# Splitting the output projections' operands inside the block before them, with one weight stream and four interleaved chunks behind the second norm

### What is the reference?

```python
S, D = 256, 2048                                   # one sequence, batch 1
def first_block(x, ...):
    hn = rms_norm(x, pre_norm_g)
    q, kv6, gates, z_a, feat_b, z_b = jnp.split(hn @ w_in, [...], axis=-1)
    o_a = nsa_mixer(q, *jnp.split(kv6, 6, axis=-1), gates, ...)     # sparse attention, 8 heads
    o_b = rwkv7_mixer(feat_b, ...)                                  # recurrent mixer, 16 heads
    mix = jnp.concatenate([o_a * jax.nn.silu(z_a), o_b * jax.nn.silu(z_b)], axis=-1)
    return x + rms_norm(mix @ w_out, post_norm_g)

def _diff_attention(h, w_in, ...):                                  # 16 heads
    q, k, v, g = jnp.split(h @ w_in, 4, axis=-1)
    ...
    return (o.reshape(B, S, 2048) * jax.nn.silu(g)) @ w_out

def _gla(h, w_in, ...):                                             # gated linear attention, 4 heads
    q, k, v, g, lr = jnp.split(h @ w_in, [...], axis=-1)
    ...
    return (o * jax.nn.silu(g)) @ w_out

def second_block(x, ...):
    x = x + _diff_attention(_rmsnorm(x, norm_g[0]), ...)
    return x + _gla(_rmsnorm(x, norm_g[1]), ...)

def reference(x, ...):
    return second_block(first_block(x, ...), ...)
```

### What was edited?

1. The operand of an output projection is no longer split at the start of that projection's block into `xt`. ACT and DVE split it during the gates' chunks of the input projection before it (`split_high`, `split_low`), two or four tiles at a time, into free tiles of `proj`; the low half replaces the product itself.
2. The weight stream runs across blocks: `side` goes on with the next projection's pieces, and each block also runs the first chunk (four pieces) of the output projection that follows.
3. Behind the second norm the first four chunks of input projection 2 are interleaved: the first quarter of the contraction for all four, then the second, and so on, in four PSUM banks. TensorE waits for each operand tile by itself. DVE scales `yg` pair by pair, where GpSimd did three quarters of it.
4. In the third layer the high and low halves for input projection 3 are made while output projection 2 runs, and the mixer's first stage comes 18 slots later. The last projection's transposes are spread over its chunks.

```diff
@@ -25,7 +25,7 @@
 D = 2048
 KT = D // P
 PIECES = 4
-LATE = PIECES + 2
+HEAD, LATE = 4, 10
 KP = KT // PIECES
 NEG = -1e30
...
-    def __init__(self, k, chunks, by_act, ready=None, xt=None):
-        self.k, self.chunks, self.ready, self.xt = k, chunks, ready, xt
+    def __init__(self, k, chunks, by_act, head=0):
+        self.k, self.chunks, self.following, self.head = k, chunks, None, head
         self.p0, self.c0 = k.pieces, k.chunks
         self.n = PIECES * len(chunks)
         self.loaded = 0
...
+        self.order = [(c, q) for q in range(PIECES) for c in range(head)]
+        self.order += [(c, q) for c in range(head, len(chunks)) for q in range(PIECES)]
+        self.last = [self.order.index((c, PIECES - 1)) for c in range(len(chunks))]
         self.starts, at = [], 0
         for c in chunks:
             a, d = k.evacs[-1]
             k.evacs.append((a + by_act(c), d + (not by_act(c))))
-            per = KP * (c["width"] // P if c["kind"] == "T" else NT)
-            for _ in range(PIECES):
-                self.starts.append(at)
-                at += per
+        for c, _ in self.order:
+            self.starts.append(at)
+            at += KP * (chunks[c]["width"] // P if chunks[c]["kind"] == "T" else NT)
         self.slots = at
 
+    def end(self, c):
+        return self.starts[self.last[c] + 1] if self.last[c] + 1 < self.n else self.slots
+
+    def reads(self, ready, high, low):
+        self.ready, self.high, self.low = ready, high, low
+
+    def width(self, i):
+        return self.chunks[self.order[i][0]]["width"]
...
     def bank(self, c):
-        return self.k.ps[:, G_BANK + (self.c0 + c) % 2, :]
+        return self.k.ps[:, c if 2 <= c < self.head else G_BANK + (self.c0 + c) % 2, :]
...
     def piece(self, pe, i):
 
-        k, p, c = self.k, self.p0 + i, i // PIECES
...
         spec, o = self.chunks[c], self.bank(c)
         w = spec["width"]
-        xt = self.xt
-        if i % PIECES == 0 and self.c0 + c >= 2:
+        if k4 == 0 and self.c0 + c >= 2 and not 2 <= c < self.head:
...
-            self.ready(pe, i)
         last = None
         for kk in range(KP):
-            kt = (i % PIECES) * KP + kk
+            kt = k4 * KP + kk
+            self.ready(pe, c, kt)
+            xh, xl = self.high(kt), self.low(kt)
             st, sp = kt == 0, kt == KT - 1
             h, l = k.wh[:, p % RING, kk, :], k.wl[:, p % RING, kk, :]
             if spec["kind"] == "T":
...
+    def side(self, split, evac, made, first, upto):
+
+        for i in range(first, self.n if upto is None else upto):
+            if i and i - 1 in self.last:
+                evac(self.last.index(i - 1))
+            while made < i + LEAD + 1:
+                if made < self.n:
+                    split(self, made)
+                elif self.following:
+                    split(self.following, made - self.n)
                 made += 1
             end = self.starts[i + 1] if i + 1 < self.n else self.slots
             for _ in range(end - self.starts[i]):
                 yield
-        evac(len(self.chunks) - 1)
+        if upto is None:
+            evac(len(self.chunks) - 1)
+
+
+def chained(first, then):
+
+    yield from first
+    yield from then
 
...
             act.wait_ge(self.tpd, h + 1)
             if h >= 2:
                 act.wait_ge(self.pvd, h - 1)
             nc.scalar.activation(self.pt[:, h % 2], k.ps[:, 2:4, 0:3 * P], ACT.Copy).then_inc(self.pte, 1)
             yield
+        yield
+        act.wait_ge(self.mxd, 8)
+        split_high(k, act, OUT1_HIGH[1], T_ZA + 4, k.o1_hi)
         yield
 
...
+                if n == 2:
+                    act.wait_ge(zd, 2)
+                    split_high(k, act, OUT1_HIGH[2], T_FEAT, k.o1_yhi)
+                    yield
+                yield
+            act.wait_ge(zd, 4)
+            split_high(k, act, OUT1_HIGH[3], T_FEAT + 4, k.o1_yhi)
+            yield
 
...
+            yield
+            yield
+            split_low(k, dve, OUT1_HIGH[3], T_FEAT + 4, k.o1_yhi, 2, k.o1_ylo)
+            yield
 
...
-                following.load(sp, RAW)
+                sparse.loads(sp, g, sum(s <= at[FINISHED] for s in g.starts) + LEAD + RAW - 1)
+                following.load(sp, PIECES + RAW)
                 sp.wait_ge(sparse.bi, 2 * SKEW_DONE)
...
+                        pe.wait_ge(lo, kt + 1)
+                g.reads(ready, lambda kt: xt[:, kt, 0:S], lambda kt: xt[:, kt, S:2 * S])
+
+                def ready_out(pe, c, kt):
+                    if c == 0 and kt % 4 == 0:
+                        pe.wait_ge(k.o1_ylo if kt >= 8 else k.o1_lo, kt % 8 // 4 + 1)
+                following.reads(ready_out, lambda kt: k.rounded[:, first_high(kt), :],
+                                lambda kt: k.rounded[:, T_ZA + kt, :])
...
-                steps = g.pe(pe)
+                steps = chained(g.pe(pe), following.pe(pe, 0, PIECES))
...
-                       sparse.act_stages(act), late)
+                steps = chained(g.act(act, lambda c: token_evac(k, g, act, c), RAW),
+                                following.act(act, None, LEAD, 0, PIECES))
+                merged(woven(steps, act_stages(act), at), sparse.act_stages(act), late)
 
             @block.vector
             def _(dve):
@@ -1667,22 +1715,31 @@
                         nc.vector.tensor_copy(k.rsb[:], k.ps[:, 0, 0:S]).then_inc(rs, 1)
                         dve.wait_ge(rs, 2)
                     scaled_evac(k, g, dve, c)
-                merged(woven(g.dve(dve, evac, RAW), dve_stages(dve), at), sparse.dve_stages(dve), late)
-
...
-def operand(k, src, xhi, xlo):
-
-
-    nc = k.nc
-
-    def act_part(q):
-        nc.scalar.activation(k.xt[:, 4 * q:4 * q + 4, 0:S], src[:, 4 * q:4 * q + 4, :], ACT.Copy).then_inc(xhi, 1)
-
-    def dve_part(dve, q):
-        dve.wait_ge(xhi, q + 1)
-        nc.vector.tensor_tensor(k.xt[:, 4 * q:4 * q + 4, S:2 * S], src[:, 4 * q:4 * q + 4, :],
-                                k.xt[:, 4 * q:4 * q + 4, 0:S].bitcast(F32), ALU.subtract).then_inc(xlo, 1)
-    return act_part, dve_part
+                steps = chained(g.dve(dve, evac, RAW), following.dve(dve, None, LEAD, 0, PIECES))
+                merged(woven(steps, dve_stages(dve), at), sparse.dve_stages(dve), late)
+
+
+def split_high(k, act, tiles, source, done):
+
+
+    n = tiles.stop - tiles.start
+    k.nc.scalar.activation(k.rounded[:, tiles, :], k.proj[:, source:source + n, :], ACT.Copy).then_inc(done, 1)
+
+
+def split_low(k, dve, tiles, source, made, count, done):
+
+
+    n = tiles.stop - tiles.start
+    dve.wait_ge(made, count)
+    k.nc.vector.tensor_tensor(k.rounded[:, source:source + n, :], k.proj[:, source:source + n, :],
+                              k.rounded[:, tiles, :].bitcast(F32), ALU.subtract).then_inc(done, 1)
+
...
+        def turned(n):
+            return g2.bank(0) if n == 0 else k.ps[:, (0, 2, 3, 0, 1, 4, 0, 1)[n], :]
...
+                if n:
+                    act.wait_ge(oo, n)
+                    split_high(k, act, slice(2 * n - 2, 2 * n), T2_G + 2 * n - 2, k.o2_hi)
+                yield
+            act.wait_ge(oo, 8)
+            split_high(k, act, slice(14, 16), T2_G + 14, k.o2_hi)
+            yield
 
...
                 nc.vector.tensor_tensor(z2, z2, k.proj[:, T2_Q + 2 * n:T2_Q + 2 * n + 2, :], ALU.mult).then_inc(oo, 1)
-                yield
+                if n:
+                    split_low(k, dve, slice(2 * n - 2, 2 * n), T2_G + 2 * n - 2, k.o2_hi, n, k.o2_lo)
+                yield
+            split_low(k, dve, slice(14, 16), T2_G + 14, k.o2_hi, 8, k.o2_lo)
+            yield
...
                     nc.gpsimd.tensor_tensor(acc[:, 0], acc[:, 0], sq[:, c % 2], ALU.add).then_inc(acd, 1)
-                pool.wait_ge(rsd, 1)
-                for q in range(1, 4):
-                    y4 = yg[:, 4 * q:4 * q + 4, :]
-                    nc.gpsimd.tensor_tensor(y4, y4, view(rsy[:, 0:1], [[0, 4], [1, S]]), ALU.mult).then_inc(tm, 1)
...
-                    for u in range(2):
-                        kt = 2 * n + u
-                        nc.scalar.activation(xt[:, kt, 0:S], k.xT[:, kt, :], ACT.Copy,
-                                             scale=k.vb[:, B_N0 + kt:B_N0 + kt + 1]).then_inc(hd, 1)
+                steps = chained(g2.act(act, lambda c: token_evac(k, g2, act, c), LEAD),
+                                g3.act(act, None, LEAD, 0, PIECES))
+
+                def square(n):
                     if n >= 2:
                         act.wait_ge(a2, n - 1)
                     else:
                         act.wait_ge(ssd, 1)
                     nc.scalar.activation(sq[:, n % 2], k.xT[:, 2 * n:2 * n + 2, :].rearrange("p j t -> p (j t)"),
                                          ACT.Square).then_inc(s2, 1)
-                steps = g2.act(act, lambda c: token_evac(k, g2, act, c), PIECES, LATE)
-                advance(steps, g2.starts[LATE])
+                for n in range(8):
+                    act.wait_ge(xd, n + 1)
```

(222 more changed lines are left out.)

210 lines of the change are left out of this document (79 added, 131 removed).

### Where does the old version spend its time?

How to read it: one execution, slowest core, us unless ns; L and a number is a source line. 1 busy time by engine, 2 the same in 40 slices (tenths; PEclk the granted TensorE clock), 3 DMA queues, 4 the chain that set the end, 5 groups by cost and what they waited for, 6 DMA issues and landing times. The chain is left out here.

```text
span 1702.1 us, 32646 instructions
## 1 busy us (share of the span) xinstructions
PE 1623.5 (95%) x14261; PEld 1552.4 (91%) x14261; DVE 1000.0 (59%) x1313; ACT 794.0 (47%) x1128; POOL 102.4 (6%) x86
## 2 busy tenths in 40 slices
PE   8999999999989989789999999998998999999899
PEld 7989988899878989789999899998998999999899
DVE  5685647746526644584444678885466654555443
ACT  6643336333335644443433488774455334444432
POOL 2110004000000001230000000000110000000000
PEclk9999999999998999999999999999999999999999
DMA  9643334433393355377766444454554655566362
GB/s 285 192 125 100 90 87 127 133 88 88 106 242 102 100 177 168 105 180 188 186 179 167 131 135 149 146 152 149 183 155 114 208 143 163 143 171 184 123 206 95
DMA packets 253590, 253.85 MB, mean 149 GB/s; under 512 B 9154, under 2 KB 249827, under 8 KB 253193
## 3 DMA queue, kind: packets, MB, share of 16 engines
q1 hardware_dynamic: 252792, 251.57, 51.3%
q0 software_dynamic: 656, 0.21, 0.1%
HBM read 249.06 MB, written 2.69 MB: 148 GB/s over the span
## 5 line engine op out<-in xcount | busy, mean ns | idle before, releaser
L218 DVE TENSOR_TENSOR w_lo<-w_raw,w_hi 128x1024 fp32r<-128x1024 f32 (+1 forms) x452 | 552.2, 1225 | 505.3 <-ACT w_hi L213 504.8
L246 PE MATMUL ps<-xt,w_hi 128*128 128x256 f32 x2736 | 800.3, 292 | 21.9 <-DVE w_lo L218 17.8
L247 PE MATMUL ps<-xt,w_hi 128*128 128x256 f32 x2736 | 778.5, 285 | 0.0
L248 PE MATMUL ps<-xt,w_lo 128*128 128x256 f32 x2736 | 778.0, 284 | 0.0
L213 ACT ACTIVATE w_hi<-w_raw 128x1024 fp32r<-128x1024 f32 (+1 forms) x452 | 470.8, 1045 | 622.2 <-PE ps L248 479.8
L246 PEld LDWEIGHTS ps<-xt,w_hi 128*128 128x128 f32 x2736 | 529.0, 193 | 46.6 <-issue 37.1
L247 PEld LDWEIGHTS ps<-xt,w_hi 128*128 128x128 f32 x2736 | 529.5, 194 | 1.5 <-issue 1.0
L248 PEld LDWEIGHTS ps<-xt,w_lo 128*128 128x128 f32 x2736 | 528.9, 193 | 0.0
L255 PE MATMUL ps<-w_hi,xt 128*128 128x256 f32 x832 | 242.7, 292 | 0.0
L256 PE MATMUL ps<-w_lo,xt 128*128 128x256 f32 x832 | 235.7, 283 | 0.0
L257 PE MATMUL ps<-w_hi,xt 128*128 128x256 f32 x832 | 235.6, 283 | 0.0
(11 more groups left out here) (391 smaller groups left out, 1390.9 us busy)
## 6 DMA issues: line engine op xcount, KB each, us to landing
w_raw<-in_a_w_in SPq DMA_DIRECT2D x128, 512.0 KB, 3.8
w_raw<-in_w_in SPq DMA_DIRECT2D x120, 512.0 KB, 3.7
w_raw<-in_b_w_in SPq DMA_DIRECT2D x96, 512.0 KB, 3.7
w_raw<-in_w_out SPq DMA_DIRECT2D x32, 512.0 KB, 3.6
w_raw<-in_a_w_out SPq DMA_DIRECT2D x32, 512.0 KB, 3.4
w_raw<-in_b_w_out SPq DMA_DIRECT2D x32, 512.0 KB, 3.8
arena<-in_x SPq DMA_DIRECT2D x4, 512.0 KB, 6.7
w_raw<-in_w_in SPq DMA_DIRECT2D x8, 256.0 KB, 4.0
```

Source lines behind the costliest of these rows:

```text
L218: k.nc.vector.tensor_tensor(k.wl[:, p % RING, :, 0:w], k.raw[:, p % RAW, :, 0:w], k.wh[:, p % RING, :, 0:w].bitcast(F32), ALU.subtract).th ...
L246: pe.matmul(os, h[:, cs], xt[:, kt, 0:S], start=st and ct == 0, stop=False, skip_group_check=True)
L247: pe.matmul(os, h[:, cs], xt[:, kt, S:2 * S], start=False, stop=False, skip_group_check=True)
L248: last = pe.matmul(os, l[:, cs], xt[:, kt, 0:S], start=False, stop=sp, skip_group_check=True)
```

### How fast was the old version?

| | before |
|---|---|
| time, median of 3 runs (lowest to highest) | 1704.81 us (1703.65 to 1704.88) |
| profiled execution: time / span of the trace | 1703.97 / 1702.1 us |
| mean granted TensorE clock | 0.984 |
| PE (TensorE matmul) busy | 1623.5 us, 95%, 14261 matmuls |
| DVE (VectorE) / ACT (ScalarE) / POOL (GpSimd) busy | 1000.0 / 794.0 / 102.4 us |
| remainder of one weight piece on DVE (line 218) | 452 times, mean 1225 ns |
| rounding of one weight piece on ACT (line 213) | 452 times, mean 1045 ns |
| scaling one chunk of 128x512 out of PSUM on DVE (line 324) | 71 times, mean 676 ns |
| splitting four operand tiles on ACT (line 1679) | 12 times, median 1040 ns |
| weights by DMA | 440 pieces of 512 KB, 8 of 256 KB |

### Did it help?

Faster: a run takes 2.3% less time than it did.

The changed kernel takes 1665.17 us (median of 4 runs, 1664.25 to 1665.93) against 1704.23 us for the kernel before in the same job. The ratio is 0.9771, 95% interval 0.9754 to 0.9788: 39 us faster. The span of the profiled execution fell from 1702.1 to 1662.8 us.

A forecast was written before the change was run, and what follows sets the result against it. The prediction took TensorE to bound the kernel nearly everywhere, with gains only where it stands still. Block starts 22, norm 2 3 and layer 3 4 us sum to 29 us, giving 1676 us, range 1663 to 1688.

The forecast's parts named there:

- The three block starts: Starts of the output projections: 28.2 us lost by TensorE, less 6 for barriers that stay, a gain of 22 us.
- 2 us for each barrier: At each block start the barrier should stay, at about 2 us of the 2.7 that one cost.
- Norm 2: Stretch behind the second norm: 18.5 us lost before, 14 to 21 expected to remain, a gain of 3 us counted.
- the chain of sums, root, reciprocal and first tiles: At norm 2, behind the last chunk: this chain stays, estimated at 7 us, plus 2 us of low-clock restart.
- a pair of tiles and a weight split: VectorE behind norm 2: 3.5 to 4.7 us against 2.9 per piece, losing 5 to 12 us over eight pairs.
- The cost of one low half: VectorE's low halves behind norm 2, two per pair of tiles, were taken at 0.47 to 1.06 us.
- Layer 3: The mixer's later start should win the 3.0 us wait and its slow restart, 4 us.
- that restart: TensorE's slow restart after layer 3's 3.0 us wait; wait and restart together were forecast at 4 us.
- The rival: Moved splits delay weight splits before output projections and VectorE paces norm 2: about 1712 us; chance of slower 0.03.

### Why was the prediction right on direction and range, and too small by 10 us?

The forecast was 1676 us, 1663 to 1688; 1665 us was measured. It had the right causes at the block starts and in layer 3, but put the gain at 29 us, and it was 39. It had three terms.

**The three block starts: 22 us forecast, 27 measured.** The forecast priced the standing still from the number of matmuls in each start (28.2 us lost in all, against the steady 8.4 per us) and left 2 us for each barrier, 6 in all, because one barrier's wait had been 2.7 us. That term was mis-sized: the waits on the barrier after the change are 0.7, 0.6 and 0.4 us, 1.7 in all. The 2.7 us were mostly a wait for the other engines, still busy with the last gate: TensorE reached that barrier at 1592.8 us and VectorE at 1595.1. After the change TensorE reaches it at 1575.5 us, VectorE at 1575.1, and little is left. The main cause of the whole result is here, and it is the chunk that each block now runs for the projection that follows. With the operands still split ahead but that chunk put back behind the barrier, the kernel took 1684.5 us (four runs, 1680.7 to 1687.2), so that chunk is worth 19.3 of the 39 us: the waits at the barriers grew to 4.1 to 6.3 us, and the granted clock in the 18 to 20 us around each start fell from 1.00 to about 0.82. Without the chunk only about 8 us are saved at the three starts, since the last gate's tiles have to be split behind the last gate in any case. Of these 8, 5.4 us fall to the last start, where the transposes were also spread over the chunks; what the split ahead is worth there by itself is not shown.

**Norm 2: 3 us forecast, 4.5 measured, and the reasoning failed.** The forecast kept 7 us for the chain of sums, root, reciprocal and first tiles, an estimate without a row; the trace after has 7.8 us from the last matmul of output projection 1 (699.67 us) to the first of input projection 2 (707.49 us). That part held. The forecast also said that VectorE, with the scaling of `yg` (the result of output projection 1) added, would need 3.5 to 4.7 us for a pair of tiles and a weight split, against 2.9 us for a piece of weights on TensorE, and would lose 5 to 12 us over eight pairs; by its own figures the upper end is 14. This step failed. Such a pair did take 3.75 us, but TensorE didn't wait for it: it issued 87 matmuls in the 10 us from 715 on, the full pace. The first three pairs came 2.06 us apart, without a weight split, and three pieces had been split beforehand, so VectorE stayed ahead through the first eight pieces.

What the forecast didn't see was a loss on the DMA queue: the weight loads stood behind a wait for the last transpose, moved by the change, and behind a bias table, and TensorE stood still for 4.5 us before the ninth piece. With five more pieces loaded ahead of that wait the kernel took 1660.7 us, 4.5 less, and the gain in this stretch was 9.7 us instead of 4.5. That 3 us came near 4.5 is luck: a loss on VectorE that didn't come and a loss on the DMA queue that was not counted offset each other. With the four chunks run one after the other on top of the earlier loads, the kernel took 1665.3 us, so the interleaving is worth 4.5 us: TensorE then waits 9.3 us for the operand instead of 3.5.

The cost of one low half was misjudged as well. The forecast took 0.47 to 1.06 us from the trace before; after the change its median is 0.48 us, at most 0.485. Before, GpSimd scaled three quarters of `yg` and added squares at that time. In that trace the two low halves that ran wholly beside GpSimd's scaling took 1.20 and 2.56 us, and the two that met no GpSimd instruction 0.47. The change took GpSimd's scaling away, and no low half of the trace after meets a GpSimd instruction. No run put the scaling back on GpSimd, so what this is worth in the kernel's time is not shown. The Trainium skill, "SBUF — State Buffer", section "Who interferes with whom", says that a VectorE instruction with two SBUF inputs contends with a GpSimd instruction that reads SBUF; by that rule the low half, which reads two SBUF tiles, gets faster when GpSimd reads nothing beside it, and the trace agrees with 1056 against 480 ns in the median.

**Layer 3: 4 us forecast, 7.5 measured.** The mechanism, the first mixer stage waiting for the first chunk's scaling, was right; the term was mis-sized. With the stage back at its early slot the kernel took 1671.9 us, 6.7 more. The wait itself is 3.0 us; the stage's 16 matmuls behind it took 6.5 us instead of 3.6, at a granted clock of 0.56 instead of 1.00. The forecast put only 1 us on that restart.

The rival, that the moved splits would delay the weight splits in front of each output projection, didn't come true: in windows of 18, 18 and 20 us the starts run at 140, 145 and 167 matmuls, against 151, 151 and 168 at the steady pace.

### What carries over to other kernels?

Here a chain that starts behind the last matmul of a stage was shortened little by moving its work, at most 8 of 27 us; what covered it was independent work of the engine that would wait, one chunk of the next projection, which needs the chain's result only for its last part. Price such a stop by the matmuls missing in its window, and count the slow clock behind it: in layer 3, 3 us of waiting cost 6.7. And when a transpose, a copy or an evacuation moves, look at what waits for its semaphore on the DMA queue: everything behind that wait moves too, here 4.5 us of the time.

### What did the runs show of the hardware?

In this kernel a barrier of all engines costs TensorE 0.4 to 0.7 us when the others are early, and 4.1 to 6.3 us with a gate's chain in front of it. The scaling of two `yg` tiles on VectorE takes 0.68 us with GpSimd idle and up to 1.19 us while GpSimd adds squares, as these lines of the changed kernel show. The addition just before it, with one input in PSUM and one in SBUF, runs wholly beside the same GpSimd instruction and keeps its 0.68 us:

```profile
714.07 0.68 DVE L2169 TENSOR_TENSOR proj<-proj,arena 128x512 f32<-128x512 f32 x1
717.23 0.68 DVE L2182 TENSOR_TENSOR arena<-ps,proj 128x512 f32<-128x512 f32 x1
717.83 1.19 DVE L2169 TENSOR_TENSOR proj<-proj,arena 128x512 f32<-128x512 f32 x1
```

```profile
712.88 1.14 POOL L2098 COPY arena<-arena 128x512 f32<-128x512 f32 x1 [23.30 <-ACT arena L2140]
716.65 1.82 POOL L2101 TENSOR_TENSOR arena<-arena 128x512 f32<-128x512 f32 x1 [2.63 <-ACT arena L2140]
```
